# Prompt sparse attention: all value products of a pair of heads in one run, in every second step

## The chip, the core and the metric

The kernel runs on 1 core of one Trainium2 chip. A core has five engines with an instruction queue each: TensorE (PE: matmuls, with PEld for the loads of its stationary operand), VectorE (DVE), ScalarE (ACT), GpSimd (POOL) and SyncE (SP, which only issues transfers here). They run side by side and wait for each other at semaphores. The metric is the device time of one execution in microseconds (us); lower is better.

## The reference

One inference step of a hybrid decoder with two layers, shared by a prompt of 1024 tokens and 8 short samples. The change touches one stage of the second layer: sparse attention over the prompt. 16 query heads of width 64 share 2 key/value heads. For each block of 128 queries, three branches are computed and gated; cut to what matters:

```
def nsa_attend(q, q_rot, gates, t, kc, vc, cmp_end, gather_sel, kw, vw, kw_pos, n_slc):
    p_cmp = masked_softmax(ein('bqhgd,bnhd->bqhgn', q, kc) * scale, mc)
    o_cmp = ein('bqhgn,bnhd->bqhgd', p_cmp, vc)
    ...
    o_sel = ein('bqhgk,bqhkd->bqhgd', masked_softmax(ein('bqhgd,bqhkd->bqhgk', q_rot, ks) * scale, ms), vs)
    ...
    o_win = ein('bqhgn,bnhd->bqhgd', masked_softmax(ein('bqhgd,bnhd->bqhgn', q_rot, kw) * scale, mw), vw)
    o = gates[..., 0:1] * o_cmp + gates[..., 1:2] * o_sel + gates[..., 2:3] * o_win
```

## The kernel before

The program is a row of stages, each a block of code for all engines that ends before the next begins. The stage here is `nsa_prompt` (from L1666). The output projection behind it (`c_out`) asks for its weights only when the stage is over.

**Units and blocks.** `units` lists 128 units: the 8 blocks of 128 queries, in order 7 down to 0, times 16 heads. Two heads in a row are a pair; there are 64 pairs, 8 for each block of queries. For block i the keys come in pieces of 128: i+1 of the selected branch, up to 5 of the window branch and 1 compressed. That makes 14, 13, 12, 11, 9, 7, 5 and 3 pieces for blocks 7 to 0. They are transposed in groups of four (`groups`): 4 groups in blocks 7 and 6, 3 in blocks 5 to 3, 2 in blocks 2 and 1, 1 in block 0.

**One unit's way.** PE computes the scores of the selected branch into `psS` banks 0 and 1 and of the window and compressed branches into banks 2 and 3 (`scores`, L1789). There is one set of these banks. DVE takes the maximum of the selected scores (L1961), adds masks to the others (L1975 to L1977) and takes their maxima (L1979, L1980). ACT computes the exponentials with their sums: L1907 for the selected branch, L1917 and L1919 for the window and the compressed one; the semaphore `win_exped` (L1921) lets PE write the next window scores (L1801). DVE takes the reciprocals of the sums (L1968), and POOL multiplies the probabilities by them and by the gates (L2019, `scaled`). PE transposes the probabilities (`turn`, L1809) into three rotating banks `psP`; from there they are copied to `pT` by DVE (L1874), but for group 1 of units with three or four groups, which ACT copies (L1913). At last PE multiplies the values with the transposed probabilities of both heads of a pair into `psO` (`products`, L1816, L1832), ACT copies this out (L1901), and POOL splits it into two parts (L2004, L2006).

**Order of the work.** Each engine runs a loop over steps s, written out in full. In PE's loop (L1850 on) step s holds: in even steps the transposes of a later pair's queries (L1779), which ACT copies (L1892) and POOL splits (L1995, L1997); the scores of unit s; a wait for `scaled` of unit s-2; the first half of the groups of unit s-2; value products of pair (s-4)//2; the second half of the groups. An even and an odd step thus share a pair's products. ACT's step s holds the output copy and query copy (even s), the selected exponential of unit s, the copy of group 1 of unit s-2, and the window exponential of unit s. DVE's step s holds the selected maximum of unit s, the reciprocal of unit s-1, the first half of the copies of unit s-2, masks and maxima of the window scores of unit s, and the second half of the copies. POOL's step s holds the query split (even s), the scaling of unit s-1 and the output split (even s).

**The products.** With `half` 0 (even s) PE waits for the copies of both units and for the last output to be read, and then runs the products of the first half of the pieces, rounded up; with `half` 1 (odd s) those of the other pieces, and signals `o_done`. Each piece has two matmuls, one for each head:

```
                    for b in range(mid) if half == 0 else range(mid, len(bs)):
                        br, a, _ = bs[b]
                        v = (vc[:] if br == 2 else vrow[:, br, a])[:, kv * DC:(kv + 1) * DC]
                        for h in range(2):
                            last = M(psO[h * DC:(h + 1) * DC], v, pT[:, q % 2, b, h], start=b == 0, stop=b == len(bs) - 1)
```

Of the kernel before, what the change touches and what calls it, by code (L numbers as in the profile page):

```python
# [1665 lines left out]
def nsa_prompt(nc, tag, z, qk, o_s, cmask, causal, early, KP, VC, gates, ident, m_hi, m_lo):  # L1666
# [17 lines left out]
    def blocks(i):  # L1684

        return ([(0, a, a * P) for a in range(i + 1)] + [(1, a, SELW + (a - w0[i]) * P) for a in range(w0[i], i + 1)] + [(2, 0, CM)])

    groups = lambda i: [blocks(i)[a:a + 4] for a in range(0, len(blocks(i)), 4)]

    KG = 2 * KVH * PT // 4  # L1690
    turn_no, copy_no = {}, {}
# [17 lines left out]
    with ExitStack() as ctx:  # L1709
# [20 lines left out]
        copied = {"act": sem("act_copied"), "dve": sem("dve_copied")}  # L1730
# [3 lines left out]
        rl_ready, scaled, o_done, o_read, o_split = (sem(n) for n in ("rl_ready", "scaled", "o_done", "o_read", "o_split"))  # L1734
# [11 lines left out]
        with nc.Block() as block:  # L1746
# [21 lines left out]
            def _(pe):  # L1768
                T, M = nc.tensor.transpose, nc.tensor.matmul

                def turn_queries(q):
                    key = ("q", q)
                    n = 2 * q // QC
                    pe.wait_ge(q_loaded[n % 2], 64 * (n // 2 + 1))
                    free_bank(pe, turn_no[key])
                    at = (2 * q) % QC
                    for h in range(2):
                        for a in range(2):
                            last = T(psP[:, turn_no[key] % BANKS, 2 * h + a], qrow[:, n % 2, a, at + h].rearrange("p w d -> p (w d)"), ident)  # L1779
                    last.then_inc(turned, 1)  # L1780
# [8 lines left out]
                def scores(s):  # L1789
                    i, kv, h = units[s]  # L1790
                    q = qT[:, (s // 2) % 2, s % 2]
                    pe.wait_ge(q_split, s // 2 + 1)
                    if s:
                        pe.wait_ge(sel_exped, s)
                    for c in range(0, (i + 1) * P, 512):
                        n = min(512, (i + 1) * P - c)
                        diag = [(i * P - c, maskR[:, 0])] if c <= i * P < c + n else []
                        last = score(psS[:, c // 512, 0:n], q[:, 1], kT[:, 0, 0, kv, c:c + n], kT[:, 1, 0, kv, c:c + n], diag)
                    last.then_inc(sel_scored, 1)
                    if s:  # L1800
                        pe.wait_ge(win_exped, s)  # L1801
                    width = (i + 1 - w0[i]) * P
                    for c in range(0, width, 512):
                        n = min(512, width - c)
                        k = slice(w0[i] * P + c, w0[i] * P + c + n)
                        score(psS[:, 2 + c // 512, 0:n], q[:, 1], kT[:, 0, 1, kv, k], kT[:, 1, 1, kv, k], [])
                    score(psS[:, 3, P:P + NK], q[:, 0], cT[:, 0, kv], cT[:, 1, kv], []).then_inc(win_scored, 1)

                def turn(u, g):  # L1809
                    key = ("t", u, g)  # L1810
                    free_bank(pe, turn_no[key])
                    for c, (_, _, at) in enumerate(groups(units[u][0])[g]):
                        last = T(psP[:, turn_no[key] % BANKS, c], pr[:, u % PB, at:at + P], ident)  # L1813
                    last.then_inc(turned, 1)

                def products(q, half):  # L1816
                    i, kv, _ = units[2 * q]
                    bs = blocks(i)
                    mid = (len(bs) + 1) // 2
                    if half == 0:  # L1820
                        for u in (2 * q, 2 * q + 1):
                            for g in range(len(groups(i))):
                                eng, count = copy_no[("t", u, g)]
                                if g >= len(groups(i)) - 2 or copy_no[("t", u, g)][0] == "act":
                                    pe.wait_ge(copied[eng], count)
                        if q:
                            pe.wait_ge(o_read, q)
                    for b in range(mid) if half == 0 else range(mid, len(bs)):
                        br, a, _ = bs[b]
                        v = (vc[:] if br == 2 else vrow[:, br, a])[:, kv * DC:(kv + 1) * DC]  # L1830
                        for h in range(2):
                            last = M(psO[h * DC:(h + 1) * DC], v, pT[:, q % 2, b, h], start=b == 0, stop=b == len(bs) - 1)  # L1832
                    if half:
                        last.then_inc(o_done, 1)

                pe.wait_ge(kv_loaded, 16 * 11)
                pe.wait_ge(consts, 1)
                for n in range(KG):
                    br, kv, a0 = n // (KG // 2), n // 2 % 2, n % 2 * 4
                    free_bank(pe, n)  # L1840
                    for c in range(4):
                        last = T(psP[:, n % BANKS, c], krow[:, br, a0 + c, kv].rearrange("p w d -> p (w d)"), ident)
                    last.then_inc(turned, 1)
                for k in range(KD):
                    last = T(psS[:, 0, k * NS:(k + 1) * NS], srow[:, k * P:(k + 1) * P], ident[0:NS, 0:NS])
# [4 lines left out]
                for s in range(NU + 4):  # L1850
                    if s % 2 == 0 and s // 2 + 1 < NPAIR:
                        turn_queries(s // 2 + 1)
                    if s < NU:
                        scores(s)
                    n = len(groups(units[s - 2][0])) if 2 <= s < NU + 2 else 0
                    if n:
                        pe.wait_ge(scaled, s - 1)
                    for g in range(n // 2):
                        turn(s - 2, g)
                    if s >= 4:  # L1860
                        products((s - 4) // 2, s % 2)
                    for g in range(n // 2, n):
                        turn(s - 2, g)

            def copy_turned(eng, copy, key):
                _, u, g = key
                i = units[u][0]
                n = turn_no[key]
                q = u // 2
                at = len(groups(i)[g])  # L1870
                eng.wait_ge(turned, n + 1)
                if q >= 2:
                    eng.wait_ge(o_done, q - 1)
                copy(pT[:, q % 2, 4 * g:4 * g + at, u % 2], psP[:, n % BANKS, 0:at]).then_inc(copied[copy_no[key][0]], 1)  # L1874
# [695 lines left out]
```

## Time and profile before

| | |
|---|---|
| median of 3 runs | 5664.29 us (5662.26 to 5665.14) |
| the profiled execution: time | 5662.31 us |
| its span, first to last instruction | 5660.7 us |
| mean granted clock of TensorE | 0.818 |
| PE busy | 3991.1 us (71%), 24780 matmul records |
| PE weight loads busy | 3604.7 us (64%) |
| DVE, ACT, POOL busy | 1454.1, 896.4, 1338.7 us (26%, 16%, 24%) |
| the prompt attention's steps | from 3888.5 to 4501 us of the span |
| its value products (L1832) | 2368 records, each 272 ns or more |

The page gives for each engine its busy time over the whole span, and a line of digits with the busy share in each of 40 slices. The granted clock is the share of TensorE's full speed that the chip allowed. Further views of the trace list waits (who waited for whom), sums for chosen stretches, and instructions in order of time.

### The profile page before, as it was taken

How to read it: one execution, taken by the hardware profiler on the slowest of the kernel's cores; microseconds unless marked ns; L12 is line 12 of the kernel's file. 1: busy time of each engine (PE TensorE's matmuls, PEld its weight loads, DVE VectorE, ACT ScalarE, POOL GpSimd, SP SyncE). 2: the span in 40 equal slices, each digit the busy share in tenths (PEclk: the TensorE clock that was granted, in tenths of full speed). 3: DMA queues.
4: the chain of work that ended last, by engine and by line, in shares of the span. 5: the costliest groups of instructions: out<-in, count | busy, mean ns of one | idle time of the engine just before them, and what ended most of it. 6: DMA issues, size and time to landing. Idle time of an engine off the chain costs nothing. (4 is left out here: it accounts for less than half of the span.)

```text
span 5660.7 us, 69259 instructions
## 1 busy us (share of the span) xinstructions
PE 3991.1 (71%) x24780; PEld 3604.7 (64%) x24780; DVE 1454.1 (26%) x2910; ACT 896.4 (16%) x2005; POOL 1338.7 (24%) x1051
## 2 busy tenths in 40 slices
PE   1999044544516699999758266457998677999996
PEld 1999033444516699988657265335876576999885
DVE  3000422233352211100120412135766422111001
ACT  1000033301121000000100011014555310000001
POOL 3432400010002333300041300003666623333000
PEclk9999555555657799999879577678999788999998
DMA  3221521151243111112148422232111121111222
GB/s 114 86 97 46 189 71 52 46 214 35 59 147 112 45 42 43 44 64 68 43 156 301 131 60 59 58 95 48 28 24 31 47 95 42 43 44 41 65 69 82
DMA packets 407489, 443.82 MB, mean 78 GB/s; under 512 B 120593, under 2 KB 367986, under 8 KB 404262
## 3 DMA queue, kind: packets, MB, share of 16 engines
q1 hardware_dynamic: 317338, 266.74, 15.3%
q10 hardware_dynamic: 76828, 120.79, 6.6%
q0 software_dynamic: 13168, 54.29, 2.7%
q8 instruction: 90, 1.47, 0.1%
q14 instruction: 65, 0.53, 0.0%
HBM read 365.47 MB, written 148.83 MB: 91 GB/s over the span
## 5 line engine op out<-in xcount | busy, mean ns | idle before, releaser
L383 PE MATMUL ffn_hid_ps<-ffn_x_hi,ffn_hid_w_hi 128*128 128x352 f32 x2112 | 690.7, 327 | 70.0 <-DVEq L415 30.2
L283 PE MATMUL ffn_down_ps<-ffn_down_w,ffn_hT 128*128 128x256 f32 x3168 | 690.9, 381 | 26.1 <-DMA ffn_down_w<-in_w_ffn_down 23.6
L383 PE MATMUL ffn_hid_ps<-ffn_x_lo,ffn_hid_w_hi 128*128 128x352 f32 x2112 | 682.0, 323 | 0.0
L383 PE MATMUL ffn_hid_ps<-ffn_x_hi,ffn_hid_w_lo 128*128 128x352 f32 x2112 | 681.5, 323 | 0.0
L283 PEld LDWEIGHTS ffn_down_ps<-ffn_down_w,ffn_hT 128*128 128x128 f32 x3168 | 604.9, 191 | 112.0 <-issue 26.8
L383 PEld LDWEIGHTS ffn_hid_ps<-ffn_x_hi,ffn_hid_w_hi 128*128 128x128 f32 x2112 | 398.1, 188 | 95.3 <-issue 53.1
L383 PEld LDWEIGHTS ffn_hid_ps<-ffn_x_hi,ffn_hid_w_lo 128*128 128x128 f32 x2112 | 398.5, 189 | 0.0
L383 PEld LDWEIGHTS ffn_hid_ps<-ffn_x_lo,ffn_hid_w_hi 128*128 128x128 f32 x2112 | 398.3, 189 | 0.0
L366 POOL TENSOR_TENSOR ffn_hid_w_hi<-ffn_hid_w,ffn_hid_zero 128x1024 fp32r<-128x1024 f32 x88 | 166.6, 1893 | 667.2 <-PEq L386 648.9
L283 PE MATMUL ab_in_ps<-ab_in_w_hi,ab_x_hi 128*128 128x436 f32 x720 | 260.3, 362 | 34.9 <-POOLq L242 30.3
L283 PE MATMUL ab_in_ps<-ab_in_w_lo,ab_x_hi 128*128 128x436 f32 x720 | 259.8, 361 | 0.0
L283 PE MATMUL ab_in_ps<-ab_in_w_hi,ab_x_lo 128*128 128x436 f32 x720 | 259.7, 361 | 0.0
L2019 POOL TENSOR_SCALAR nsa_p_pr<-nsa_p_pr,nsa_p_rl,gates_p 128x63 f32<-128x63 f32 (+8 forms) x384 | 247.3, 657 | 29.3 <-DVE nsa_p_rl L1968 16.3
L632 PE MATMUL dil_p_psT<-c_ident,dil_p_q 128*128 128x128 f32 x48 | 21.4, 447 | 278.8 <-DMA dil_p_mask<-const_mask_a 278.8
L396 ACT ACTIVATE ffn_hid_e<-ffn_hid_ps 128x352 f32<-128x352 f32 x132 | 61.3, 464 | 984.6 <-PE ffn_hid_ps L383 984.6
L368 POOL TENSOR_TENSOR ffn_hid_w_lo<-ffn_hid_w,ffn_hid_w_hi 128x1024 fp32r<-128x1024 f32 x88 | 211.2, 2400 | 13.1 <-issue 3.5
L317 DVE TENSOR_TENSOR ffn_down_o<-ffn_down_ps,ffn_down_r 128x256 f32<-128x256 f32 x72 | 30.6, 424 | 686.3 <-PE ffn_down_ps L283 686.3
L409 DVE SCALAR_TENSOR_TENSOR ffn_hT<-ffn_hid_e,ffn_hid_ps 128x352 f32 x132 | 68.8, 521 | 523.9 <-ACT ffn_hid_e L396 523.9
L1783 PE MATMUL nsa_p_psS<-nsa_p_kT,nsa_p_qT 128*128 128x512 f32 (+3 forms) x384 | 151.5, 395 | 63.1 <-ACTq L1921 58.7
L632 PEld LDWEIGHTS dil_p_psT<-c_ident,dil_p_q 128*128 128x128 f32 x48 | 9.9, 206 | 283.9 <-DMA dil_p_mask<-const_mask_a 222.1
L1813 PE MATMUL nsa_p_psP<-c_ident,nsa_p_pr 128*128 128x128 f32 x1184 | 187.2, 290 | 3.2 <-POOLq L2020 2.9
L1874 DVE COPY nsa_p_pT<-nsa_p_psP 128x512 f32<-128x512 f32 (+3 forms) x272 | 154.6, 578 | 128.5 <-PE nsa_p_psP L1813 126.4
(486 smaller groups left out, 7211.8 us busy)
## 6 DMA issues: line engine op xcount, KB each, us to landing
out<-in_cache_a_kv ACTq DMA_DIRECT2D x8, 4088.0 KB
ffn_hid_w<-in_w_ffn_gate SPq DMA_DIRECT2D x44, 512.0 KB, 3.7
ffn_hid_w<-in_w_ffn_up SPq DMA_DIRECT2D x44, 512.0 KB, 3.7
ffn_down_w<-in_w_ffn_down ACTq DMA_DIRECT2D x8, 2816.0 KB, 10.4
z_ab<-ab_in_o SPq DMA_DIRECT2D x90, 218.0 KB, 2.0
ab_in_w<-in_w_in_ab POOLq DMA_DIRECT2D x10, 1744.0 KB, 7.9
dil_s_kv<-in_cache_a_kv SPq DMA_DIRECT2D x16, 1024.0 KB, 32.8
cmp_pg<-in_cache_c_cmp_kv SPq DMA_DIRECT2D x128, 128.0 KB, 2.0
```

The lines of the kernel that those rows point to most:

```text
L283: last = nc.tensor.matmul(ps[:, q % BANKS, 0:n], x[:, k, t * P:(t + 1) * P], y[:, s, k, :], start=(k == 0 and m == 0), stop=(k == kc - 1 a ...
L317: nc.vector.tensor_tensor(ot[:, b], ps[:, b, 0:n], rt[:, b], ALU.add).then_inc(copied[0], 1)
L366: nc.gpsimd.tensor_tensor(hi, wt[:], zero[:].to_broadcast([P, D]), ALU.subtract)
L368: nc.gpsimd.tensor_tensor(rest, wt[:], hi.bitcast(F32), ALU.subtract)
L383: last = nc.tensor.matmul(ps[:, g, m, 0:N], w[:, m, k, :], x[:, k, cols], start=(k == 0 and n == 0), stop=(k == KD - 1 and n == 2))
L396: nc.scalar.activation(e[:, (s * G + g) % 2], ps[:, g, 0, 0:N], ACT.Tanh, scale=0.5).then_inc(e_ready, 1)
L409: nc.vector.scalar_tensor_tensor(out=out(g), in0=e[:, (s * G + g) % 2], scalar=1.0, in1=ps[:, g, 0, 0:N], op0=ALU.add, op1=ALU.mult)
L632: nc.tensor.transpose(psT[:, pair, 0], qt[:, j, c], ident)
L1783: M(out, q, hi, start=True, stop=False)
L1813: last = T(psP[:, turn_no[key] % BANKS, c], pr[:, u % PB, at:at + P], ident)
L1874: copy(pT[:, q % 2, 4 * g:4 * g + at, u % 2], psP[:, n % BANKS, 0:at]).then_inc(copied[copy_no[key][0]], 1)
L2019: g.tensor_scalar(pr[:, j, at:at + n], pr[:, j, at:at + n], rl[:, j, br:br + 1], gate(col), ALU.mult, ALU.mult)
```

## The change

`products` loses its argument `half`. All pieces of a pair are multiplied in one run, in the even step, where before the first half stood; the odd step has no products. The waits ahead of the run are the ones that stood ahead of the first half. The signal `o_done` follows the run's last matmul, one step earlier than before. The number of matmuls is the same.

```diff
-                def products(q, half):
+                def products(q):
                     i, kv, _ = units[2 * q]
                     bs = blocks(i)
-                    mid = (len(bs) + 1) // 2
-                    if half == 0:
-                        for u in (2 * q, 2 * q + 1):
-                            for g in range(len(groups(i))):
-                                eng, count = copy_no[("t", u, g)]
-                                if g >= len(groups(i)) - 2 or copy_no[("t", u, g)][0] == "act":
-                                    pe.wait_ge(copied[eng], count)
-                        if q:
-                            pe.wait_ge(o_read, q)
-                    for b in range(mid) if half == 0 else range(mid, len(bs)):
-                        br, a, _ = bs[b]
+                    for u in (2 * q, 2 * q + 1):
+                        for g in range(len(groups(i))):
+                            eng, count = copy_no[("t", u, g)]
+                            if g >= len(groups(i)) - 2 or copy_no[("t", u, g)][0] == "act":
+                                pe.wait_ge(copied[eng], count)
+                    if q:
+                        pe.wait_ge(o_read, q)
+                    for b, (br, a, _) in enumerate(bs):
                         v = (vc[:] if br == 2 else vrow[:, br, a])[:, kv * DC:(kv + 1) * DC]
                         for h in range(2):
                             last = M(psO[h * DC:(h + 1) * DC], v, pT[:, q % 2, b, h], start=b == 0, stop=b == len(bs) - 1)
-                    if half:
-                        last.then_inc(o_done, 1)
+                    last.then_inc(o_done, 1)
...
-                    if s >= 4:
-                        products((s - 4) // 2, s % 2)
+                    if s >= 4 and s % 2 == 0:
+                        products((s - 4) // 2)
```

On PE, in block 6 of the queries (four groups, 13 pieces), an odd step and the even step behind it read before, from the last scores of the odd step on (L1813 transposes of probabilities, L1832 products, L1779 transposes of queries, L1783 and L1784 scores):

```order
L1784 MATMUL nsa_p_psS<-nsa_p_cT,nsa_p_qT 128x64
L1813 MATMUL nsa_p_psP<-c_ident,nsa_p_pr 128x128 x8
L1832 MATMUL nsa_p_psO<-nsa_p_pT,nsa_p_vrow 64x128 x12
L1832 MATMUL nsa_p_psO<-nsa_p_pT,nsa_p_vc 64x128 x2
L1813 MATMUL nsa_p_psP<-c_ident,nsa_p_pr 128x128 x5
L1779 MATMUL nsa_p_psP<-c_ident,nsa_p_qrow 128x128 x4
...
L1813 MATMUL nsa_p_psP<-c_ident,nsa_p_pr 128x128 x8
L1832 MATMUL nsa_p_psO<-nsa_p_pT,nsa_p_vrow 64x128 x14
L1813 MATMUL nsa_p_psP<-c_ident,nsa_p_pr 128x128 x5
```

and now:

```order
L1784 MATMUL nsa_p_psS<-nsa_p_cT,nsa_p_qT 128x64
L1813 MATMUL nsa_p_psP<-c_ident,nsa_p_pr 128x128 x13
L1779 MATMUL nsa_p_psP<-c_ident,nsa_p_qrow 128x128 x4
...
L1813 MATMUL nsa_p_psP<-c_ident,nsa_p_pr 128x128 x8
L1829 MATMUL nsa_p_psO<-nsa_p_pT,nsa_p_vrow 64x128 x24
L1829 MATMUL nsa_p_psO<-nsa_p_pT,nsa_p_vc 64x128 x2
L1813 MATMUL nsa_p_psP<-c_ident,nsa_p_pr 128x128 x5
```

The odd step's products are gone, so its two runs of transposes follow each other; the even step has all 26 matmuls of its pair between its two runs of transposes. (The products' line is L1829 in the changed kernel; lines behind the change are 4 lower.)

On PE again, in block 4 (three groups, 11 pieces), an even step and the odd step behind it read before:

```order
L1813 MATMUL nsa_p_psP<-c_ident,nsa_p_pr 128x128 x4
L1832 MATMUL nsa_p_psO<-nsa_p_pT,nsa_p_vrow 64x128 x12
L1813 MATMUL nsa_p_psP<-c_ident,nsa_p_pr 128x128 x7
...
L1813 MATMUL nsa_p_psP<-c_ident,nsa_p_pr 128x128 x4
L1832 MATMUL nsa_p_psO<-nsa_p_pT,nsa_p_vrow 64x128 x8
L1832 MATMUL nsa_p_psO<-nsa_p_pT,nsa_p_vc 64x128 x2
L1813 MATMUL nsa_p_psP<-c_ident,nsa_p_pr 128x128 x7
```

and now:

```order
L1813 MATMUL nsa_p_psP<-c_ident,nsa_p_pr 128x128 x4
L1829 MATMUL nsa_p_psO<-nsa_p_pT,nsa_p_vrow 64x128 x20
L1829 MATMUL nsa_p_psO<-nsa_p_pT,nsa_p_vc 64x128 x2
L1813 MATMUL nsa_p_psP<-c_ident,nsa_p_pr 128x128 x7
...
L1813 MATMUL nsa_p_psP<-c_ident,nsa_p_pr 128x128 x11
```

Here only group 0 (4 transposes) stands ahead of the products; group 1, which ACT copies, and group 2 stand behind all 22 matmuls in the even step, and directly behind group 0 in the odd step.

## Rows read from the trace of the kernel before

**Rows 1.** Sums by stretch: length, busy us (and count) of each engine, clock, DMA; blocks 6, 2, 0.

```profile
core 0: us, PE busy (x) PEld busy (x) DVE busy (x) ACT busy (x) POOL busy (x), PEclk, DMA share, GB/s
...
3974.60:4058.70 84.10, 84.10 (x843) 75.12 (x843) 68.15 (x160) 49.90 (x128) 58.47 (x80) 1.00 0.12 27
...
4306.50:4375.40 68.90, 54.69 (x501) 45.27 (x500) 44.89 (x128) 32.37 (x115) 48.15 (x80) 1.00 0.14 32
...
4441.10:4492.90 51.80, 43.39 (x288) 37.21 (x288) 33.31 (x138) 24.60 (x109) 38.18 (x75) 0.74 0.10 22
```

**Rows 2.** Waits in the stage: who for whom, us in total, times, longest.

```profile
ACT nsa_p_pT L1913 <- PE nsa_p_psP L1813: 99.8, 48, 2.6
```

**Rows 3.** Timeline, ACT, steps 2 to 6: start us, length, instruction, [idle before <-releaser].

```profile
3902.05 0.79 ACT L1917 ACTIVATE nsa_p_pr<-nsa_p_psS,nsa_p_nm 128x640 f32<-128x640 f32 x1 [1.25 <-DVE nsa_p_nm L1980]
...
3907.23 0.80 ACT L1917 ACTIVATE nsa_p_pr<-nsa_p_psS,nsa_p_nm 128x640 f32<-128x640 f32 x1 [1.25 <-DVE nsa_p_nm L1980]
...
3912.39 0.80 ACT L1917 ACTIVATE nsa_p_pr<-nsa_p_psS,nsa_p_nm 128x640 f32<-128x640 f32 x1 [1.25 <-DVE nsa_p_nm L1980]
...
3917.67 0.80 ACT L1917 ACTIVATE nsa_p_pr<-nsa_p_psS,nsa_p_nm 128x640 f32<-128x640 f32 x1 [0.71 <-DVE nsa_p_nm L1980]
...
3923.39 0.80 ACT L1917 ACTIVATE nsa_p_pr<-nsa_p_psS,nsa_p_nm 128x640 f32<-128x640 f32 x1 [0.71 <-DVE nsa_p_nm L1980]
```

**Rows 4.** The products' line L1832: count, shortest/median/longest ns.

```profile
L1832 PE MATMUL nsa_p_psO<-nsa_p_pT,nsa_p_vrow x2112: 272/273/476, 3910.4 to 4500.7; 128*64 128x128 f32 x192
```

**Rows 5.** Timeline, block 6: even step's transposes and products; three window exponentials (odd, even, odd).

```profile
4004.93 0.80 ACT L1917 ACTIVATE nsa_p_pr<-nsa_p_psS,nsa_p_nm 128x640 f32<-128x640 f32 x1 [1.06 <-DVE nsa_p_nm L1980]
...
4007.25 1.09 PE L1813 MATMUL nsa_p_psP<-c_ident,nsa_p_pr 128*128 128x128 f32 x8
4008.27 1.75 PE L1832 MATMUL nsa_p_psO<-nsa_p_pT,nsa_p_vrow 128*64 128x128 f32 x28
4009.95 0.77 PE L1813 MATMUL nsa_p_psP<-c_ident,nsa_p_pr 128*128 128x128 f32 x5
...
4010.22 0.80 ACT L1917 ACTIVATE nsa_p_pr<-nsa_p_psS,nsa_p_nm 128x640 f32<-128x640 f32 x1 [0.96 <-DVE nsa_p_nm L1980]
...
4015.39 0.80 ACT L1917 ACTIVATE nsa_p_pr<-nsa_p_psS,nsa_p_nm 128x640 f32<-128x640 f32 x1 [1.05 <-DVE nsa_p_nm L1980]
```

**Rows 6.** Timeline, block 4: window exponentials odd, even, odd; the even step's products.

```profile
4175.91 0.79 ACT L1917 ACTIVATE nsa_p_pr<-nsa_p_psS,nsa_p_nm 128x640 f32<-128x640 f32 x1
...
4178.68 1.53 PE L1832 MATMUL nsa_p_psO<-nsa_p_pT,nsa_p_vrow 128*64 128x128 f32 x24
...
4180.83 0.60 ACT L1913 ACTIVATE nsa_p_pT<-nsa_p_psP 128x512 f32<-128x512 f32 x1 [2.05 <-PE nsa_p_psP L1813]
4181.32 0.79 ACT L1917 ACTIVATE nsa_p_pr<-nsa_p_psS,nsa_p_nm 128x640 f32<-128x640 f32 x1
...
4182.57 0.50 PE L1783 MATMUL nsa_p_psS<-nsa_p_kT,nsa_p_qT 128*128 128x512 f32 x1 [0.71 <-ACTq L1921]
...
4186.52 0.79 ACT L1917 ACTIVATE nsa_p_pr<-nsa_p_psS,nsa_p_nm 128x640 f32<-128x640 f32 x1
```

**Rows 7.** Timeline, block 3: window exponentials odd, even, odd; DVE's last maximum.

```profile
4258.50 0.68 ACT L1917 ACTIVATE nsa_p_pr<-nsa_p_psS,nsa_p_nm 128x512 f32<-128x512 f32 x1
...
4263.37 0.68 ACT L1917 ACTIVATE nsa_p_pr<-nsa_p_psS,nsa_p_nm 128x512 f32<-128x512 f32 x1
...
4267.62 0.21 DVE L1980 TENSOR_REDUCE nsa_p_nm<-nsa_p_psS 128x1 f32<-128x63 f32 x1
...
4268.02 0.68 ACT L1917 ACTIVATE nsa_p_pr<-nsa_p_psS,nsa_p_nm 128x512 f32<-128x512 f32 x1
```

**Rows 8.** Timeline, block 1: group 1's transpose and copy; the next step's transposes.

```profile
4402.84 0.33 PE L1813 MATMUL nsa_p_psP<-c_ident,nsa_p_pr 128*128 128x128 f32 x1
...
4403.72 0.28 DVE L1874 COPY nsa_p_pT<-nsa_p_psP 128x128 f32<-128x128 f32 x1
...
4405.88 0.66 PE L1813 MATMUL nsa_p_psP<-c_ident,nsa_p_pr 128*128 128x128 f32 x4 [0.47 <-POOLq L2020]
```

**Rows 9.** Timeline, block 0: the odd step's products.

```profile
4473.52 0.70 PE L1832 MATMUL nsa_p_psO<-nsa_p_pT,nsa_p_vc 128*64 128x128 f32 x4 [0.26 <-POOLq L2020]
```

## The prediction

> **What bounds the kernel now.** Only the prompt attention stage is touched, 604 of 5660.7 us, so the 40 slices of the page only place it. I read the sums by stretch first, one stretch for each block of 128 queries. In block 6 TensorE (PE) is busy for all 84.1 us; in block 2 for 54.7 of 68.9 us and in block 0 for 43.4 of 51.8 us, there at a granted clock of 0.74, a mix of the two levels, while blocks 6 and 2 have the full one [rows 1]. So "PE is full" holds only for the first blocks. The list of waits says who is short elsewhere: ACT waits 99.8 us for turned probabilities on their way from PE [rows 2]. That wait is the clue: in blocks of three groups ACT's copy of group 1 can start only when PE has passed the value products.
>
> The measure I use is the distance between two window exponentials (L1917), since each step has one and the next step's window scores wait for it. "Even" and "odd" are steps s of the loop; s even turns queries too.
>
> **The floor of a step.** Steps 2 and 3 have no value products yet: their exponentials lie 5.18 and 5.16 us apart (3902.05, 3907.23, 3912.39) [rows 3]. PE was not full there. This is the loop window scores, transposes of group 0, DVE copy, masks and maximum, ACT exponential, next window scores. It needs 5.17 us with no product at all. From step 4 on, with 28 records of products in each step (a float32 matmul leaves two records), the distances are 5.28 and 5.72 us [rows 3]. A step emptied of products therefore gets back 0.1 to 0.55 us, not the whole run.
>
> **Price of a record and of a switch.** One record lasts 0.27 us, pipelined [rows 4]; the run of 28 takes 1.75 us, so a further record costs (1.75-0.27)/27 = 0.055 us [rows 5]. Eight transposes take 1.09 us, one each (1.09-0.27)/7 = 0.117 us; from the last of them (4008.07) to the first product 0.20 us pass, from the last product (4009.75) to the next transpose 0.20 us [rows 5]. Taking a run out of a step thus frees its records and 0.40-0.055-0.117 = 0.23 us of switches. By the Trainium skill, "TensorE: Matmul & The Clock Gate", section "Step-by-step: what each phase is for", a weight load is pulled ahead of matmuls in flight; by that rule the switches would be hidden and the 0.23 us nothing. The gaps of 0.20 us speak against it here.
>
> **What the change does, by block.** The even step gets all records of the pair, the odd step none. The work and the waits ahead of the run stay: they already stood at the even half. Nothing is added on another engine. The output copy (L1901) stays at its place in ACT's order; its signal comes a step earlier, which helps nobody, and no queue of SP or POOL is moved past anything.
>
> Block 7 (six pairs with products): PE is full, a pair takes 5.28+5.72 = 11.00 us [rows 3]. After: the even step 5.28+28x0.055 = 6.81, the odd step falls to the floor, 5.17. Sum 11.98, +0.98 a pair, **+5.9 us**.
>
> Block 6: exponentials at 4004.93, 4010.22, 4015.39 [rows 5] give 5.29 and 5.17, already close to the floor on one side. The extra run (24 records, 1.31 us, in six pairs and 28 in two) lies on a full PE; the odd step can give back only 5.29-5.17 = 0.12, and PE's small stall before window scores about 0.1. +1.1 a pair, **+8.8 us**.
>
> Blocks 5 and 4 (three groups: group 0 before the products, 1 and 2 behind them). In block 4 ACT waits 2.05 us for PE until 4180.83 and copies group 1, and the exponential follows at 4181.32; PE then waits 0.71 us for it before the window scores of the next step [rows 6]. So the run is on the chain although PE is not full. A natural test stands in the rows: the even step has 24 records, the odd one 20, and the distances are 5.41 and 5.20 us, 0.21 apart, where 4x0.055 = 0.22 [rows 6]. After: even 5.41+20x0.055 = 6.51; odd the floor of 5.17, just 0.03 under what it takes with 20 records, because there the DVE side of the loop ends last. Sum 11.68 against 10.61, +1.07, **+8.6 us** for block 4. Block 5 has 24 records on both sides, so both steps stand at 5.41 by the same rule: 6.73+5.17 against 10.82, +1.08, **+8.6 us**.
>
> Block 3: 20 and 16 records, distances 4.87 and 4.65 (4258.50, 4263.37, 4268.02). The DVE maximum ends at 4267.62+0.21 = 4267.83, so without products the exponential could start at 4267.86 and not 4268.02 [rows 7]: odd 4.49, even 4.87+16x0.055 = 5.75. +0.72 a pair, **+5.8 us**.
>
> Blocks 2 and 1 (two groups): group 1's copy is queued on DVE behind the window work, so PE has slack. In block 1 the transpose starts at 4402.84 and is copied only at 4403.72; 8 more records push it by 0.44 us, which with its own 0.33 us still fits. What ends the pair is POOL: PE waits 0.47 us for the scaled probabilities until 4405.88 [rows 8]. In block 2 twelve records (0.66 us) overrun that slack by some 0.5 us, but the next transposes wait for POOL as well. **0**, at most +0.3 us a pair in block 2.
>
> Block 0 (one group, products before it): the odd step's products wait for POOL until 4473.52 and hold back the only transposes by up to their 0.70 us [rows 9]. Without them these start up to 0.5 us earlier, and the loop through query copy, POOL's split and scale gets that; four slow records more in the even step eat part. I take -0.4 a pair, **-3 us** (bounds 0 and -5).
>
> Sum: 5.9+8.8+8.6+8.6+5.8-3 = +34.7 us. The profiled execution took 5662.31 us, 2.0 below the median of 5664.29; I add the sum to the median: 5699, rounded down to **5698 us** for what the start and end of each block may save. The next stage asks for its weights only after this one, so nothing later absorbs the shift. Bounds of the open term, what an emptied odd step returns: nothing at all gives 6x1.54+8x1.33+8x1.32+8x1.1+8x0.9 = 46 us less 3, 5707; a floor 0.35 us lower than any step shows gives about 13 us less, 5685.
>
> **Rivals.**
> (A) PE is the bound throughout and its queue runs ahead over the pair: then records only move and each of the 64 pairs saves 0.23 us, -15 us, **5649 us**, faster. For it: block 6 is busy 84.1 of 84.1 us [rows 1]. It decides if an odd step can end sooner than 5.17 us; the empty steps 2 and 3, which did not, speak against it [rows 3]. Score banks are single, so PE cannot start the next window scores before the exponential. 0.03.
> (B) The run is off the chain in blocks 5 to 3 (ACT's copy hides elsewhere): only blocks 7 and 6 lose, 5.9+8.8-3 = 12 us, **5676 us**, or less if block 0 gives more, which touches "no change". The 0.21 us between 24 and 20 records speaks against it [rows 6]. 0.07.
> (C) PE's clock falls. The rows show the full clock in block 2 at 79% busy and 0.74 in block 0 at 84%, behind blocks with long pauses [rows 1]. After the change PE pauses 1.5 to 2 us in a row in each odd step, and its busy share in block 6 sinks to 84.1/92.9 = 91%; blocks 5 to 3 should lie between that and the 79%. If blocks 4 and 3 ran at 0.9, the 5.5 us of matmuls on the chain of a pair would cost 0.6 us more in 16 pairs, +10: **5708 us**; at 0.74 some 30 more. The Trainium skill, same page, section "A second HAM failure mode: psum-queue depth-cycling", says a stream that pauses often between groups of matmuls makes the clock swing between its levels. By that rule this is the outcome; block 2, with pauses in each step and the full clock, does not agree. 0.12.
>
> **How the numbers follow.** The chain as worked out: 0.78. Slower by over 0.2% (11 us, about what a measurement here can tell from none) covers it, C and most of B: 0.91; within 0.2%: 0.05; faster: 0.04. Range 5682 to 5716: the bounds of the sum, 5685 and 5707, with C's first price above.
>
> **What would show it.** Right: one run of 52 to 56 records in even steps of blocks 7 to 6, distances of exponentials alternating 6.5 to 6.8 and 5.17 us down to block 4, 5.75 and 4.5 in block 3, unchanged in blocks 2 and 1; PE's busy time in block 6 unchanged while the stretch grows by 9 us; waits of PE for L1921 up. Wrong: odd steps below 5.0 us (A), even steps of blocks 5 to 3 as long as before (B), a clock under 1.00 in blocks 6 to 2 (C), or any change outside this stage.

## The result, and the profile after

The changed kernel takes 5706.74 us (median of 6 runs, 5694.95 to 5709.18) against 5665.27 us before (6 runs, 5662.26 to 5669.17): ratio 1.0069, 95% interval 1.0056 to 1.0082. It is slower by 39 us, 41 between the medians. The prediction was 5698 us, 5682 to 5716. The profiled execution after took 5705.57 us with a span of 5704.0 us, before 5662.31 and 5660.7.

First the view of sums by stretch. The stretches run from the first window exponential of a block of queries to that of the next, blocks 7 to 0. Before:

```profile
core 0: us, PE busy (x) PEld busy (x) DVE busy (x) ACT busy (x) POOL busy (x), PEclk, DMA share, GB/s
3891.40:3978.30 86.90, 84.44 (x779) 73.86 (x779) 68.97 (x155) 51.44 (x126) 56.64 (x73) 0.96 0.12 26
3978.30:4062.40 84.10, 84.10 (x845) 75.13 (x843) 68.01 (x160) 50.26 (x128) 58.00 (x80) 1.00 0.12 27
4062.40:4149.00 86.60, 81.52 (x795) 71.00 (x794) 62.83 (x147) 48.55 (x128) 56.85 (x81) 1.00 0.12 26
4149.00:4234.20 85.20, 77.43 (x743) 66.81 (x742) 57.72 (x144) 46.02 (x130) 54.78 (x81) 1.00 0.12 26
4234.20:4310.80 76.60, 63.88 (x593) 52.16 (x591) 47.22 (x129) 42.49 (x129) 51.18 (x81) 1.00 0.13 29
4310.80:4379.00 68.20, 53.96 (x495) 44.66 (x494) 44.41 (x128) 31.82 (x115) 47.63 (x80) 1.00 0.15 32
4379.00:4444.90 65.90, 49.43 (x400) 39.96 (x398) 37.12 (x130) 28.01 (x112) 44.74 (x81) 0.90 0.15 33
4444.90:4494.90 50.00, 42.92 (x273) 36.64 (x273) 32.76 (x137) 23.14 (x104) 37.60 (x77) 0.71 0.05 12
```

and after:

```profile
3893.60:3985.70 92.10, 84.17 (x783) 72.97 (x783) 68.45 (x155) 51.46 (x125) 56.18 (x72) 0.98 0.11 24
3985.70:4078.70 93.00, 85.31 (x848) 75.57 (x846) 66.90 (x160) 50.27 (x129) 58.53 (x81) 1.00 0.11 24
4078.70:4176.80 98.10, 83.75 (x816) 74.02 (x813) 61.48 (x147) 48.44 (x129) 58.91 (x85) 0.98 0.10 23
4176.80:4270.10 93.30, 76.17 (x739) 66.68 (x738) 57.40 (x144) 46.80 (x130) 53.97 (x78) 1.00 0.11 24
4270.10:4352.30 82.20, 62.66 (x588) 52.05 (x587) 46.97 (x130) 43.40 (x130) 51.07 (x80) 1.00 0.12 27
4352.30:4423.00 70.70, 54.73 (x474) 48.62 (x476) 44.33 (x127) 31.88 (x114) 46.82 (x79) 0.91 0.14 31
4423.00:4488.50 65.50, 47.95 (x414) 42.04 (x411) 37.68 (x130) 28.01 (x112) 44.69 (x80) 0.89 0.15 33
4488.50:4538.50 50.00, 41.69 (x265) 37.41 (x265) 31.48 (x137) 22.55 (x104) 37.54 (x77) 0.67 0.05 12
```

Two things are to be seen. The work is the same: PE's busy sums differ by 1.3 us (537.7 and 536.4). And the stretches of blocks 7 to 3 are longer by 5.2, 8.9, 11.5, 8.1 and 5.6 us, block 2 by 2.5, the last two by -0.4 and 0. Together 41.4 us, of the 43.3 by which the spans of the two profiled executions differ; 2.2 more had come before the first window exponential, ahead of anything the change touches. PE was full in block 6 before (84.1 of 84.1); now it is idle for 7.7 of 93.0 us.

The window exponentials of the timeline, in block 7 (odd, even, odd, even), block 4 (odd, even, odd) and block 3 (even, odd), answer to [rows 3], [rows 6] and [rows 7]; L1913 is the changed kernel's line for L1917:

```profile
3920.72 0.80 ACT L1913 ACTIVATE nsa_p_pr<-nsa_p_psS,nsa_p_nm 128x640 f32<-128x640 f32 x1 [0.71 <-DVE nsa_p_nm L1976]
...
3925.89 0.79 ACT L1913 ACTIVATE nsa_p_pr<-nsa_p_psS,nsa_p_nm 128x640 f32<-128x640 f32 x1 [1.13 <-DVE nsa_p_nm L1976]
...
3932.69 0.80 ACT L1913 ACTIVATE nsa_p_pr<-nsa_p_psS,nsa_p_nm 128x640 f32<-128x640 f32 x1 [0.70 <-DVE nsa_p_nm L1976]
...
3937.86 0.79 ACT L1913 ACTIVATE nsa_p_pr<-nsa_p_psS,nsa_p_nm 128x640 f32<-128x640 f32 x1 [1.12 <-DVE nsa_p_nm L1976]
...
4193.80 0.79 ACT L1913 ACTIVATE nsa_p_pr<-nsa_p_psS,nsa_p_nm 128x640 f32<-128x640 f32 x1 [1.25 <-DVE nsa_p_nm L1976]
...
4196.57 2.40 PE L1829 MATMUL nsa_p_psO<-nsa_p_pT,nsa_p_vrow 128*64 128x128 f32 x40
4198.80 0.39 PE L1829 MATMUL nsa_p_psO<-nsa_p_pT,nsa_p_vc 128*64 128x128 f32 x4
...
4199.82 0.60 ACT L1909 ACTIVATE nsa_p_pT<-nsa_p_psP 128x512 f32<-128x512 f32 x1 [2.87 <-PE nsa_p_psP L1813]
4200.31 0.79 ACT L1913 ACTIVATE nsa_p_pr<-nsa_p_psS,nsa_p_nm 128x640 f32<-128x640 f32 x1
...
4205.46 0.79 ACT L1913 ACTIVATE nsa_p_pr<-nsa_p_psS,nsa_p_nm 128x640 f32<-128x640 f32 x1 [1.25 <-DVE nsa_p_nm L1976]
...
4290.97 0.68 ACT L1913 ACTIVATE nsa_p_pr<-nsa_p_psS,nsa_p_nm 128x512 f32<-128x512 f32 x1
...
4295.46 0.69 ACT L1913 ACTIVATE nsa_p_pr<-nsa_p_psS,nsa_p_nm 128x512 f32<-128x512 f32 x1 [0.92 <-DVE nsa_p_nm L1976]
```

In these rows a step's length is the distance between two exponentials. In blocks 7 and 6 the run in an even step delays the exponential behind it, that of the odd step; in blocks 5 to 3, where the run stands ahead of ACT's copy, it delays the even step's own. In block 7 a step with all 56 records of a pair takes 6.80 us (3925.89 to 3932.69) and an empty one 5.17, the length that empty steps had before [rows 3]. In block 4 the even step takes 6.51 us (4193.80 to 4200.31) and the odd one 5.15; the run of 44 records stands ahead of ACT's copy at 4199.82, which waited 2.87 us for it. Block 3's odd step takes 4.49 us. In an emptied step the exponential waits for DVE alone, 1.25 us in block 4, and no longer for PE's transposes.

One thing is new, from the timeline of the last even step of block 5:

```profile
4171.13 4.29 PE L1829 MATMUL nsa_p_psO<-nsa_p_pT,nsa_p_vrow 128*64 128x128 f32 x44
```

Elsewhere in this block 44 records take 2.62 us, as in this row of the same view 60 us earlier:

```profile
4111.70 2.62 PE L1829 MATMUL nsa_p_psO<-nsa_p_pT,nsa_p_vrow 128*64 128x128 f32 x44
```

The granted clock went from 2.4 to 1.2 GHz in the run and back. This one step cost 1.7 us (8.39 us where its neighbours take 6.72). More such falls lie in block 2 (clock 0.91, before 1.00).

### The profile page after: what moved, and what is told of

Same layout as the page of the kernel before. It is cut to its first block and busy times, and to the rows that moved or that the text cites. A ratio compares the mean times of both kernels' runs of the same rounds, so it can differ in the third digit from the quotient of the medians.

```text
span 5704.0 us, 69267 instructions
## 1 busy us (share of the span) xinstructions
PE 3989.8 (70%) x24780; PEld 3614.0 (63%) x24780; DVE 1450.3 (25%) x2910; ACT 897.8 (16%) x2005; POOL 1338.5 (23%) x1051
## 5 line engine op out<-in xcount | busy, mean ns | idle before, releaser
L1783 PE MATMUL nsa_p_psS<-nsa_p_kT,nsa_p_qT 128*128 128x512 f32 (+3 forms) x384 | 152.0, 396 | 94.9 <-ACTq L1917 92.1
L1813 PE MATMUL nsa_p_psP<-c_ident,nsa_p_pr 128*128 128x128 f32 x1184 | 178.2, 289 | 4.5 <-POOLq L2016 4.3
```

Source lines behind the costliest of these rows:

```text
L1783: M(out, q, hi, start=True, stop=False)
```

## Experiments

The ten kernels ran in three sets, each beside the kernel before on one chip. The median of the kernel before was 5659.3 us in the first (`e1_all_odd`, `e2_skip_odd`, `e3_repeat_odd`, `e5_merged_early`), 5665.0 in the second (`e4_early_copy`, `e6_merge_low`, `e7_scale_first`, `e8_both`) and 5668.6 in the third (`e9_odd_filled`, `e10_merged_again`). Kernels of different sets are compared by their ratios. For the blocks I use the lengths of the stretches in the profiled execution, since they hold a term of 2 us that whole times, which scatter by 10, do not.

**1. Theory and rivals on trial: where the run stands.** The theory: a step has a floor that does not depend on the products, and records added to the other step count in full. Its first rival: PE is the bound over the pair. The kernel `e1_all_odd` is the changed one with the run in the odd step.

```diff
-                    if s >= 4 and s % 2 == 0:
+                    if s >= 4 and s % 2 == 1:
                         products((s - 4) // 2)
```

> All products of a pair in one run in the odd step instead of the even one. Floor theory (a step needs 5.17 us in blocks 7 to 4 and 4.5 us in block 3 even when empty, and every record added to a step counts 0.055 us): block 7 pairs 5.72+1.54 and 5.17 = 12.4 us, block 6 about 12.0, block 5 11.9, block 4 11.7, block 3 10.25; the sum over blocks 7 to 3 is about +44 us on before, block 0 adds up to 6 because its odd step's products stand ahead of the transposes that POOL releases: 5709 to 5717 us. If PE were the bound with slack shared between steps, it would not matter where the run stands and switches would be saved: 5650 us.

Measured: 5749.86 us, ratio 1.0161 (1.0144 to 1.0178), 33 us above the upper end that was expected. The pattern holds where the clock does: block 7 steps of 5.16 and 7.25 us, block 6 of 5.16 and 6.83. In blocks 5 and 4 most steps with the run took 8.32 and 8.15 us instead of 6.7 and 6.5 (one in each kept 6.73 and 6.51). The sums by stretch of blocks 6, 5, 4 and 3:

```profile
3989.00:4085.30 96.30, 84.58 (x841) 75.68 (x841) 66.51 (x162) 52.01 (x128) 58.38 (x81) 1.00 0.10 23
4085.30:4190.30 105.00, 88.59 (x793) 80.14 (x793) 61.33 (x148) 49.44 (x128) 55.92 (x80) 0.90 0.10 21
4190.30:4295.00 104.70, 85.98 (x739) 77.18 (x739) 57.33 (x145) 46.83 (x129) 54.44 (x81) 0.89 0.10 21
4295.00:4379.40 84.40, 63.16 (x594) 54.34 (x594) 46.21 (x129) 43.42 (x129) 51.38 (x80) 0.98 0.12 26
```

The clock is 0.90 and 0.89 in blocks 5 and 4, a mix of the two levels. The timeline of PE in block 5 shows what PE did before it fell, a pause of 1.96 us and then 48 records at half speed:

```profile
4112.23 0.50 PE L1783 MATMUL nsa_p_psS<-nsa_p_kT,nsa_p_qT 128*128 128x512 f32 x1 [1.96 <-ACTq L1917]
...
4113.74 4.29 PE L1829 MATMUL nsa_p_psO<-nsa_p_pT,nsa_p_vrow 128*64 128x128 f32 x44
4117.86 0.39 PE L1829 MATMUL nsa_p_psO<-nsa_p_pT,nsa_p_vc 128*64 128x128 f32 x4
```

The same place of the changed kernel, with a pause of 1.32 us, kept the clock:

```profile
4110.18 0.50 PE L1783 MATMUL nsa_p_psS<-nsa_p_kT,nsa_p_qT 128*128 128x512 f32 x1 [1.32 <-ACTq L1917]
```

The changed kernel has a second, shorter pause in each pair of steps (0.58 us in block 5), which `e1_all_odd` lacks at the place shown. As I read the rows, the queries' transposes of the even step share out the empty time next to them there, while with the run in the odd step it comes in one piece; that is argued, and number 2 tests only whether the idle time matters. The length of the pause alone does not decide it. Block 3 of the same run has pauses of 2.07 us, and all but one of its runs of products go at full speed, as here:

```profile
4329.57 0.50 PE L1783 MATMUL nsa_p_psS<-nsa_p_kT,nsa_p_qT 128*128 128x512 f32 x1 [2.07 <-ACTq L1917]
...
4330.87 1.97 PE L1829 MATMUL nsa_p_psO<-nsa_p_pT,nsa_p_vrow 128*64 128x128 f32 x32
```

The mere moving of the run costs about 50 us more than the change did (44 beside `e10_merged_again`). By the traces the stage is 48 us longer: 6 in blocks 7 and 6, with no more falls than before, 18 in blocks 5 and 4, 2 in block 3 and 22 in blocks 2 to 0, where the clock is 0.87, 0.77 and 0.62.

**2. Is it the pause?** `e9_odd_filled` puts the whole run in the odd step as well, and fills the even step with the first half of its pieces again, into columns that nobody reads (added work).

```diff
-                    for b in range(mid) if half == 0 else range(mid, len(bs)):
+                    for b in range(mid) if half == 0 else range(len(bs)):
...
-                            last = M(psO[h * DC:(h + 1) * DC], v, pT[:, q % 2, b, h], start=b == 0, stop=b == len(bs) - 1)
+                            last = M(psO[h * DC:(h + 1) * DC, 1 - half], v, pT[:, q % 2, b, h], start=b == 0, stop=b == (len(bs) if half else mid) - 1)
```

> All products in the odd step as in e1_all_odd, and the even step runs the first half of them again into columns that nobody reads, as work that fills PE's pause (1.96 us in block 5 of e1_all_odd). Clock theory (the granted clock fell in blocks 5 and 4 of e1_all_odd because of these pauses, and the 48 records then ran at half speed: odd steps of 8.3 us where the count gives 6.73): no fall in blocks 6 to 3, block 5 at 97 us and not 105, block 4 at 93 and not 105; with 2 us more for the filled even steps of these two blocks and 7 us more for those of blocks 7 and 6 and 3, about 5735 us, some 15 less than e1_all_odd although PE does more. If the 8.3 us had another cause in the place of the run (a queue, a bank), they stay: 5760 us.

Measured: 5719.54 us, ratio 1.0092 (1.0075 to 1.0109). By the ratios that is 39 us less than `e1_all_odd`, with some 1280 more records (40 pieces of the eight blocks together, 8 pairs, 2 heads, 2 records of a matmul). Blocks 5 and 4:

```profile
4083.30:4180.80 97.50, 92.42 (x995) 81.95 (x994) 62.90 (x148) 48.70 (x128) 56.41 (x80) 1.00 0.11 24
4180.80:4276.40 95.60, 87.84 (x935) 77.25 (x934) 58.28 (x144) 46.04 (x130) 55.02 (x81) 1.00 0.11 24
```

In place of the pause of 1.96 us stands one of 0.58:

```profile
4109.29 0.50 PE L1783 MATMUL nsa_p_psS<-nsa_p_kT,nsa_p_qT 128*128 128x512 f32 x1 [0.58 <-ACTq L1921]
```

The two blocks take 97.5 and 95.6 us at full clock against 105.0 and 104.7 (97 and 93 were expected); the steps with the run are 6.72 and 6.50 us, as the count of records gives. So the idle time of PE, not the place of the run, made the 8.3 us. Whether it was the length of one pause or PE's idle time as a whole is not told apart, since the filling changes both. The size was missed: 15 us less were expected, because I did not count what `e1_all_odd` loses in blocks 2 to 0. There `e9_odd_filled` is 18 us shorter, at clocks of 0.98, 0.92 and 0.82. The Trainium skill, "TensorE: Matmul & The Clock Gate", section "A second HAM failure mode: psum-queue depth-cycling", says that a stream which pauses often between groups of matmuls makes the clock swing. Blocks 5 and 4 of `e1_all_odd` agree with it (0.90 and 0.89); its block 3, with a pause of 2.07 us in each pair of steps and a clock of 0.98, does not.

**3. Does emptying return what was read?** `e3_repeat_odd`: even steps as in the changed kernel, odd steps with their half again, unread (added work).

```diff
-                    for b in range(mid) if half == 0 else range(mid, len(bs)):
+                    for b in range(len(bs)) if half == 0 else range(mid, len(bs)):
...
-                            last = M(psO[h * DC:(h + 1) * DC], v, pT[:, q % 2, b, h], start=b == 0, stop=b == len(bs) - 1)
+                            last = M(psO[h * DC:(h + 1) * DC, half], v, pT[:, q % 2, b, h], start=b == (mid if half else 0), stop=b == len(bs) - 1)
```

> The even step runs all products of the pair as in the changed kernel, and the odd step runs the second half again into columns that nobody reads (added work, result unchanged). Floor theory: even steps as in the changed kernel, odd steps as before: before + 46 us = 5712 us, and this minus the changed kernel is what emptying the odd step returned, 5 to 12 us. Clock theory (the falls of the granted clock at the end of block 5 and in block 2 of the changed kernel come from PE's long pauses in the emptied odd steps): here the clock stays full from block 6 to block 2, and block 2 is back at 68 us.

Measured: 5715.98 us, ratio 1.0101 (1.0084 to 1.0117), 57 us over before where 46 were expected. By steps it is exact: 6.80 and 5.73, 6.38 and 5.29, 6.73 and 5.41, 6.50 and 5.19, 5.74 and 4.65 us in blocks 7 to 3, the long ones of the changed kernel and the short ones of before. Blocks 7 to 3 sum to 46.5 us over before, of which the changed kernel has 39.3; emptying returned 7 there, or 9 without the fall in block 5. The other half of the claim holds as well: no fall of the clock from block 6 through block 1. Blocks 2 and 1 are:

```profile
4358.40:4426.60 68.20, 58.58 (x589) 49.51 (x590) 44.33 (x127) 31.84 (x114) 46.88 (x79) 1.00 0.15 32
4426.60:4491.60 65.00, 48.40 (x474) 39.60 (x472) 37.42 (x131) 28.06 (x112) 44.99 (x81) 1.00 0.15 34
```

Block 2 is back at 68.2 us. Of the rest of the 57 us, block 0 has 3 and the time behind the stage 7; I did not trace either to a cause.

**4. Emptying alone.** `e2_skip_odd` is the changed kernel with only the first half of the pieces in the even step, as it was before; the second half of the products is left out, so the odd step has none.

```diff
-                    for b, (br, a, _) in enumerate(bs):
+                    mid = (len(bs) + 1) // 2
+                    for b, (br, a, _) in enumerate(bs[:mid]):
...
-                            last = M(psO[h * DC:(h + 1) * DC], v, pT[:, q % 2, b, h], start=b == 0, stop=b == len(bs) - 1)
+                            last = M(psO[h * DC:(h + 1) * DC], v, pT[:, q % 2, b, h], start=b == 0, stop=b == mid - 1)
```

> The odd half of the products is left out (the output misses the values of the second half of the pieces); the even step is as in the kernel before. Floor theory: only what an emptied odd step returns, 0.55 us in six pairs of block 7, 0.12 in block 6, 0.25 in block 5, 0.03 in block 4, 0.15 in block 3, up to 0.5 in block 0: 8 to 12 us less than before, 5653 to 5657 us. If PE were the bound, some 1100 records of 0.055 us and the switches go: 70 us less, 5595 us.

Measured: 5660.65 us, ratio 1.0002 (0.9993 to 1.0012), no change at all. PE's rival, 70 us less, is refuted: nearly half of the products of the stage may be dropped for nothing. But the 8 to 12 us did not come either. In the profiled execution blocks 7, 6 and 3 are shorter by 3.9, 1.4 and 1.6 us as expected (odd steps 5.17, 5.16 and 4.50 us), and then block 1 reads:

```profile
4366.80:4434.80 68.00, 47.79 (x327) 40.82 (x325) 37.59 (x129) 28.05 (x112) 45.61 (x83) 0.77 0.14 32
```

with clock 0.77 (before 0.90) and 2.1 us longer. Less work for PE, more time at half clock. The stage is 5.8 us shorter in this trace, but the profiled execution (5654.80 us) is the fastest of the ten, 6 us under their median. So the trace does not stand for the whole times, and that these show nothing stays open.

**5. The copy behind the run.** `e4_early_copy` is the kernel before with group 1 turned ahead of the products where there are three groups; `e5_merged_early` is the same edit on the changed kernel.

```diff
-                    for g in range(n // 2):
+                    early = 2 if n == 3 else n // 2
+                    for g in range(early):
                         turn(s - 2, g)
...
-                    for g in range(n // 2, n):
+                    for g in range(early, n):
                         turn(s - 2, g)
```

> The kernel before (half of the products in each step), but in blocks 5, 4, 3 PE transposes group 1, which ACT copies, ahead of the products. Chain theory: all steps of these blocks fall to the floor, 5.17, 5.17 and 4.5 us: 4 us less in block 5, 2 in block 4, 4 in block 3, 5655 us. If PE's own work or another wait is next at once: no change, 5665 us.

> The changed kernel, but in the blocks with three groups (5, 4, 3) PE transposes group 1, the one that ACT copies, ahead of the products instead of behind them. Chain theory (ACT's copy and with it the window exponential waits behind the run): even steps of blocks 5, 4, 3 fall from 6.73, 6.51, 5.74 to what PE itself needs, about 6.15, 5.8, 4.8 us; the kernel gains 18 us on the changed one, 5688 us. If the run is on the path for PE's own work alone, nothing changes: 5706 us.

`e4_early_copy`: 5647.26 us, ratio 0.9969 (0.9957 to 0.9981), 18 us less where 10 were expected. Blocks 5, 4 and 3:

```profile
4058.70:4141.30 82.60, 80.50 (x795) 70.77 (x793) 62.83 (x146) 49.80 (x128) 56.62 (x81) 1.00 0.12 27
4141.30:4223.40 82.10, 76.89 (x742) 66.49 (x741) 57.55 (x143) 47.82 (x129) 54.42 (x81) 1.00 0.13 27
4223.40:4295.40 72.00, 64.11 (x594) 52.50 (x594) 46.46 (x128) 44.31 (x129) 51.43 (x80) 1.00 0.14 31
```

4.0, 3.1 and 4.6 us less, 11.7 in all, and the steps are at the floor (5.16 and 4.50 us). Blocks 1 and 0 give 3 back at a lower clock (0.85 and 0.50, before 0.90 and 0.71). The whole times show 18; what lies between is not traced. In the timeline the copy now comes while the products run, and the exponential waits for DVE:

```profile
4154.87 1.31 PE L1832 MATMUL nsa_p_psO<-nsa_p_pT,nsa_p_vrow 128*64 128x128 f32 x20
4154.98 0.60 ACT L1914 ACTIVATE nsa_p_pT<-nsa_p_psP 128x512 f32<-128x512 f32 x1 [0.73 <-PE nsa_p_psP L1813]
...
4156.83 0.80 ACT L1918 ACTIVATE nsa_p_pr<-nsa_p_psS,nsa_p_nm 128x640 f32<-128x640 f32 x1 [1.25 <-DVE nsa_p_nm L1981]
```

`e5_merged_early`: 5676.22 us, ratio 1.0033 (1.0023 to 1.0043), 20 us less than the changed kernel by the ratios (28 by its second measurement, number 9), 18 expected. Blocks 5, 4 and 3 take 89.4, 86.0 and 72.8 us (98.1, 93.3 and 82.2 in the changed kernel). The even steps of blocks 5 and 4 need 5.94 and 5.58 us, without a pause of PE (6.15 and 5.8 were expected); in block 3 both steps lie at 4.5, the first two pairs apart, and the merged run is free.

**6. Blocks 2 to 0.** `e6_merge_low` merges the runs there only.

```diff
-                    mid = (len(bs) + 1) // 2
+                    mid = len(bs) if i <= 2 else (len(bs) + 1) // 2
...
-                    if half:
+                    if half == (i > 2):
                         last.then_inc(o_done, 1)
```

> All products of a pair in the even step in blocks 2, 1, 0 only; blocks 7 to 3 as before. In the changed kernel block 2 took 2.6 us more than before and block 0 the same. If block 2's time comes from clock falls that follow on pauses in the blocks ahead of it, there is no change here: 5665 us. If it comes from the 12 records that overrun DVE's slack: 2 to 3 us more, 5668 us.

Measured: 5659.21 us, ratio 0.9997 (0.9988 to 1.0006), no change. So the merged run is free in these blocks, and the 12 records don't overrun a slack that counts. But block 2 has a clock of 0.96 and 69.2 us also here, with nothing changed ahead of it:

```profile
4308.40:4377.60 69.20, 53.45 (x490) 46.51 (x491) 44.50 (x127) 31.84 (x114) 47.93 (x80) 0.96 0.14 32
```

The falls in block 2 come from block 2's own emptied steps, not from the blocks ahead. The emptied step has a pause of 1.73 us in one piece, where the kernel before had 0.77 and 0.99 us. Behind one of them the 24 records take 2.39 us:

```profile
4356.76 0.44 PE L1783 MATMUL nsa_p_psS<-nsa_p_kT,nsa_p_qT 128*128 128x384 f32 x1 [1.73 <-ACTq L1921]
...
4357.93 2.39 PE L1832 MATMUL nsa_p_psO<-nsa_p_pT,nsa_p_vrow 128*64 128x128 f32 x24
```

One pair earlier, behind the same pause, they take 1.53 us.

**7. POOL's chain.** Why is the run free there? `e7_scale_first` changes the order on POOL: in even steps it scales the unit's probabilities before it splits the next queries.

```diff
-                    if s % 2 == 0 and s // 2 + 1 < NPAIR:
-                        split_queries(s // 2 + 1)
                     if 1 <= s <= NU:
...
                         g.drain().then_inc(scaled, 1)
+                    if s % 2 == 0 and s // 2 + 1 < NPAIR:
+                        split_queries(s // 2 + 1)
```

> The kernel before, but POOL scales the unit's probabilities before it splits the next queries in even steps, not after. If POOL's chain (query copy, split, scaling, transposes) sets the pair in blocks 2 to 0, which is why the products there cost nothing, it is cut by the split's 2 us: pairs fall from 8.5, 8.1, 6.8 us to about 8.3, 7.6 and 6: 8 to 12 us less, 5655 us. If the chain is elsewhere: no change; if the later split now holds up scores: slower.

Measured: 5650.60 us, ratio 0.9974 (0.9965 to 0.9983), 15 us less where 8 to 12 were expected. Blocks 2 and 1:

```profile
4305.90:4372.30 66.40, 52.76 (x495) 44.29 (x494) 44.37 (x128) 31.83 (x114) 47.50 (x80) 1.00 0.15 33
4372.30:4433.20 60.90, 42.70 (x400) 34.80 (x398) 37.11 (x131) 28.01 (x112) 44.66 (x81) 1.00 0.16 36
```

1.8 and 5.0 us less, the steps of block 1 at 3.80 us, where their medians had been 4.32 and 3.81. The clock, 1.00 here and 0.90 before in block 1, explains little of it: at 1.00 `e3_repeat_odd` still took 65.0 us there. Block 0 gives 0.9 and not the 5 or so expected. In all, the stage is 8.5 us shorter, of the 11.7 by which the two profiled executions differ; the rest of the 15 is not traced.

**8. Both.** `e8_both` has the edits of `e4_early_copy` and `e7_scale_first`.

> The earlier transposes of group 1 in blocks 5 to 3 and POOL's scaling before the split, both on the kernel before. They act in different blocks, so the gains add up if both theories hold: about 20 us less than before, 5645 us.

Measured: 5639.27 us, ratio 0.9956 (0.9942 to 0.9970), 25 us less than before where 20 were expected, and the best of all: it beats both kernels. In its trace blocks 5, 2 and 1 take 82.7, 66.2 and 60.9 us.

**9. The changed kernel again** (`e10_merged_again`, no edit), beside number 2.

> The changed kernel again, on the chip of the run above. Floor theory: 40 us over before, 5700 to 5710 us, even steps of 6.8, 6.39, 6.73, 6.51 and 5.74 us in blocks 7 to 3 and odd ones at 5.17 and 4.5 as in its first trace; what may differ is only the places and the number of the clock's falls.

Measured: 5715.61 us, ratio 1.0083 (1.0066 to 1.0099), 47 us over before where 40 were expected; the interval overlaps that of the first measurement (1.0056 to 1.0082). In blocks 7 to 3 the steps are those of its first trace to 0.03 us, the falls apart. Block 5 ran at full clock this time and took 96.4 us, and one fall came at the end of block 4 instead (95.0 us). The falls move from run to run, and with them 1.7 us each in these blocks.

## Why the prediction was right

**The floor.** Read from two steps that had no products yet: 5.17 us [rows 3]. After: 5.17 in blocks 7 and 6, 5.16 in block 5, 5.15 in block 4; block 3 4.50 against 4.49 worked out from DVE's end [rows 7]. Right to 0.02 us.

**Price of a record.** 0.055 us [rows 5]. Even steps of blocks 7, 5, 4 and 3: 6.80, 6.73, 6.51, 5.74 us against 6.81, 6.73, 6.51, 5.75. Right. The 0.23 us of the switches enter rival A alone, and no run tests them.

**By block**, predicted and measured: block 7 +5.9 and +5.2; block 6 +8.8 and +8.9; block 5 +8.6 and +11.5; block 4 +8.6 and +8.1; block 3 +5.8 and +5.6. The 0.7 us that block 7 lacks are mostly one step of the trace before the change, 5.80 us long at the lower clock of the stage's start; `e6_merge_low`, whose block 7 is the same, has 5.17 there and 86.3 us in all. Block 5's surplus is 1.7 us for the fall of the clock and 1.3 us for its first pair of steps, where I had counted all eight alike. Both of its steps are long, 6.27 and 6.95 us: the first is still delayed by a run that stands behind ACT's copy, as in block 6, and the second already by the next run, ahead of the copy. Block 5 so has nine long steps, and both of these runs have the 52 records of a pair of block 6.

**Blocks 2 and 1**: 0 predicted, +2.5 and -0.4 measured. The reason was right, that POOL's chain ends the pair (experiment 7), and experiment 6 shows the run to be free in whole times. The 2.5 us are the clock's, which is a part of rival C. The sign that was named for it, a clock under 1.00 in blocks 6 to 2, did come, but in single steps of blocks 5 and 2 (0.98 and 0.91) and not as a mean of 0.9 over blocks 4 and 3.

**Block 0**: -3 predicted, 0 measured. This step failed: "Without them these start up to 0.5 us earlier, and the loop ... gets that". `e6_merge_low` does not show it either (50.2 us). Whether the lower clock took it (0.67 in the changed kernel and 0.60 in `e6_merge_low`, before 0.71) or the loop never ran through these products, no run here tells apart.

**The sum** was +34.7 us, the trace says +41.4 and the medians 41: of the 7 missing, 3 are block 5's, 2.5 block 2's and 3 block 0's, less 1.7 in the others. All three lie on the same side, and so the median came out 9 us above the forecast, about halfway to the upper bound. The share of the clock in them, some 4 us, moves from run to run.

**Rivals.** (A), PE the bound with slack over the pair, is refuted by `e2_skip_odd` and by the change itself, which was slower. (B), the run off the chain in blocks 5 to 3, is refuted by `e4_early_copy`: taking the copy from behind the run brings all these steps to the floor. The waits of PE for the window exponential rose from 57 to 92 us, as forecast. (C) is the one I under-read. I argued from block 2's full clock at 79% busy. That was a poor guide: in the changed kernel block 3 kept the full clock at 76% busy (62.66 of 82.2 us) and block 5 lost it once at 85%, the pauses came out at 1.32 us in blocks 5 and 4 and 1.1 in block 3, not at 1.5 to 2, and `e1_all_odd` lost about 50 us more than the change with the same work, most of it at a lower clock. Experiments 2 and 3 show that filling PE's idle time took the falls away in the blocks where they were looked for; what sets off a single fall stays open.

## What to carry to other kernels

When two steps share a loop that has a floor of its own, work taken out of one step returns only what that step stands above its floor, and work put into the other costs its full length wherever it lies on the chain: spread it. Where another engine sets the step, as in blocks 2 to 0, it costs nothing. Look for steps that happen to be empty (the start of a pipeline) to read the floor directly, and at what stands behind a long run on an in-order queue: one group of four transposes ahead of it gained 18 us in the kernel before and 20 in the changed one, half of what the merging had cost. On TensorE look at the granted clock when work is moved, since PE's pauses move with it. Of two kernels with the same products, the one with the shorter pauses had the higher clock in blocks 5 and 4 (1.32 us against 1.96) and in block 2 (0.99 against 1.73); block 3 of `e1_all_odd` shows that this is no rule.

## What I had not expected

Filling a pause of PE with useless matmuls makes the kernel faster: `e9_odd_filled` does some 1280 records more than `e1_all_odd` and is 39 us shorter by the ratios, because the granted clock stays at 2.4 GHz in blocks 5 and 4 and is higher in blocks 2 to 0. A pause of 1.96 us in every second step was mostly followed by falls to 1.2 GHz in blocks 5 and 4, one of 1.32 us mostly was not, and yet pauses of 2.07 us in block 3 left the clock at 2.4 GHz in all but one step. A fall costs 1.7 us here because it meets a run of 44 records: 4.29 us instead of 2.62. And nearly half of the stage's products can be left out with no gain in whole times (ratio 1.0002).
